# Output projections of five stages by Strassen's scheme in a hybrid gMLP and short-convolution trunk

## The edit

The output projections of s = 2 to 6 use the seven products too: the 16 row blocks of y and the two position blocks form the 2x2 split of y, and pairs of output rows that of w_out. VectorE makes four sums of y (t0 in the last tile, t1, t2 and t3 at the head of the projection), ScalarE seeds banks, and each e product is added to two rows of x. The sums of w_out are made once a layer on VectorE, one in each of the 16 tiles of s = 2, 3 and 6 (for layers 1, 2 and 3), stored to HBM, and loaded in pieces of 128x1024 into a ring of two weight slots; the unsummed pieces come on GpSimd's queue. The spatial weights (wsb) lend their room and are loaded again for s = 4 and 5. Apart from this, the last four quarters of x are asked for one by one between the first stores of weight sums instead of ahead of them.

```diff
@@ -64,6 +64,29 @@
 ROOT_BLOCKS = (4, 7)


+OUT_SEVEN = (2, 3, 4, 5, 6)
+JOBS = {2: 1, 3: 2, 6: 3}
+SPATIAL = (0, 4, 5)
+DUO = (("a1", 0), ("a1", 1), ("a2", 0), ("a2", 1), ("e", 0), ("e", 1), ("b1", 0), ("b1", 1),
+       ("b2", 0), ("c", 0), ("b2", 1), ("c", 1), ("b3", 0), ("b3", 1))
+PRODUCTS = tuple((part, 2 * d + u) for d in range(2) for part, u in DUO)
+WEIGHT_OF = {"a1": 0, "a2": 1, "e": 0, "b1": 1, "b2": 2, "c": 3, "b3": 3}
+RAW = ("a1", "a2", "b3")
+BANK_OF = {"a1": BA, "a2": BA, "e": BE, "b1": BB, "b2": BB, "b3": BB, "c": BC}
+OUTPUT_OF = {"a2": (0, 0), "c": (0, 1), "b3": (1, 0), "b2": (1, 1)}
+ROWS_AT = {5: 1, 6: 2, 7: 2, 8: 1, 9: 1, 10: 1, 11: 1, 12: 1, 13: 1, 14: 1, 15: 1, 16: 1, 17: 1, 18: 1}
+def finals():
+    nth = [0, 0]
+    for i, (part, m) in enumerate(PRODUCTS):
+        if part in OUTPUT_OF:
+            kk, tb = OUTPUT_OF[part]
+            yield i, part, m, 2 * m + kk, tb, nth[tb]
+            nth[tb] += 1
 def is_a(s):
     return STAGES[s][0] % 2 == 0
...
                     self.tile_end[s, "b", j] = (s, "b3", 1, j)
                 self.bank = 0
             self.last_y[s] = self.y_ops
+            if s in OUT_SEVEN:
+                self.stored_at[s] = list(self.stores)
+                f0, f1, f2 = self.order
+                self.ring[s] = (f0, f1)
+                self.order = [f2, f1, f0]
+                for part, m in PRODUCTS:
+                    self.take((s, "o", part, m), BANK_OF[part][m % 2])
+                self.tile_end[s, "ring", 0] = (s, "o", "b3", 3)
+                self.tile_end[s, "ring", 1] = (s, "o", "c", 2)
+                for _, _, _, _, tb, n in finals():
+                    self.norm(s, p * T + tb * TB, n)
+                continue
             if s < LAST:
                 for dp in range(4):
...
@@ -360,6 +398,13 @@
         hsum = [side[:, 8192 + i * 2048:8192 + (i + 1) * 2048].rearrange("p (k t) -> p k t", k=4) for i in range(4)]
         hq = [[hT[:, 4 * i:4 * i + 4, tb * TB:(tb + 1) * TB] for tb in range(2)] for i in range(2)]
         wbuf = [wslot[i][:, :] for i in range(NSLOT)] + [wextra, gslot]
+        t0_sb = side[:, 0:4096].rearrange("p (k t) -> p k t", k=8)
+        t1_sb = side[:, 4096:8192].rearrange("p (k t) -> p k t", k=8)
+        t3_sb = wsb[:, :].bitcast(BF16).rearrange("p (k t) -> p k t", k=8)
+        yq = [[y_sb[:, 8 * i:8 * i + 8, tb * TB:(tb + 1) * TB] for tb in range(2)] for i in range(2)]
+        moving = {"a1": yq[0][0], "a2": yq[1][0], "e": t0_sb, "b1": t1_sb, "b2": yq[0][1], "c": yq[1][1], "b3": t3_sb}
+        job_raw = wsb[:, :].bitcast(BF16)
+        job_out = [hT[:, 2 * i:2 * i + 2, TB:T] for i in range(2)]
         hraw = side[:, 0:8192].rearrange("p (k t) -> p k t", k=KD)
         sq_ring = side[:, 8192:16384]
...
+                if s in OUT_SEVEN:
+                    base = tsum_base(s)
+                    def product(i, ks, fresh):
+                        part, m = PRODUCTS[i]
+                        b, _ = N.psum[s, "o", part, m]
+                        W = piece(s, i).rearrange("p (k c) -> p k c", k=8)
+                        for k in ks:
+                            if part == "a2" and m < 2 and k >= 6:
+                                e.wait_ge(y_done, y_count(s, 8 + k, 0))
+                            n = e.matmul(banks[b][:, :], lhsT=W[:, k, :], rhs=moving[part][:, k, :], start=(fresh and k == 0), stop=(k == 7), skip_group_check=True)
+                        if 7 in ks:
+                            n.then_inc(full[b], 1)
+                    e.wait_ge(y_done, y_count(s, 13, 0))
+                    for i, (part, m) in enumerate(PRODUCTS):
+                        if i not in (2, 3):
+                            e.wait_ge(*piece_in(s, i))
+                        if part == "a1":
+                            bank_for((s, "o", "a1", m))
+                            product(i, range(8), True)
+                        elif part == "a2":
+                            if m == 0:
+                                for n in (2, 3):
+                                    e.wait_ge(*piece_in(s, n))
+                                    wait_emptied((s, "o", "a1", n - 2))
+                                    product(n, range(6), False)
+                                for n in (2, 3):
+                                    product(n, range(6, 8), False)
+                            elif m > 1:
+                                wait_emptied((s, "o", "a1", m))
+                                product(i, range(8), False)
+                        elif part == "e":
+                            bank_for((s, "o", "e", m))
+                            e.wait_ge(tsum_done, base + 2)
+                            product(i, range(8), True)
+                        elif part == "b1":
+                            wait_emptied((s, "o", "a1", m))
+                            e.wait_ge(tsum_done, base + 3)
+                            product(i, range(8), False)
+                        elif part == "b2":
+                            wait_emptied((s, "o", "b1", m))
+                            e.wait_ge(tsum_done, base + 4)
+                            product(i, range(8), False)
+                        elif part == "c":
+                            wait_emptied((s, "o", "b1", m))
+                            product(i, range(8), False)
+                        else:
+                            wait_emptied((s, "o", "b2", m))
+                            e.wait_ge(tsum_done, base + 5)
+                            product(i, range(8), False)
+                    continue
                 if s < LAST:
                     for k in range(KD):
                         dp, dd = k // 2, k % 2
...
@@ -1033,6 +1152,38 @@
                         e.activation(out=conv[:, :], in_=xcb[:, 2:T + 2], func=AF.Copy, scale=cst[:, w2:w2 + 1]).then_inc(tap2_done, 1)
                         if p == 0:
                             e.activation(out=halo[:, lb, j, :], in_=xcb[:, T:T + 2], func=AF.Copy).then_inc(halo_set, 1)
+                if s in OUT_SEVEN:
+                    def seed_b(m):
+                        a = wait_full((s, "o", "a1", m))
+                        b, n = N.psum[s, "o", "b1", m]
+                        e.wait_ge(emptied[b], n - 1)
+                        e.activation(out=banks[b][:, :], in_=banks[a][:, :], func=AF.Copy).then_inc(emptied[a], 1)
+                    def seed_c(m):
+                        b = wait_full((s, "o", "b1", m))
+                        c, n = N.psum[s, "o", "c", m]
+                        e.wait_ge(emptied[c], n - 1)
+                        e.activation(out=banks[c][:, :], in_=banks[b][:, :], func=AF.Copy).then_inc(emptied[b], 1)
+                    def square_of(fs):
+                        for _, part, m, k, tb, n in fs:
+                            wait_emptied((s, "o", part, m))
+                            square(s, p * T + tb * TB, TB, n, k)
+                    order = list(finals())
+                    seed_b(0)
+                    seed_b(1)
+                    square_of(order[0:2])
+                    seed_c(0)
+                    seed_c(1)
+                    square_of(order[2:6])
+                    seed_b(2)
+                    seed_b(3)
+                    square_of(order[6:10])
+                    seed_c(2)
+                    seed_c(3)
+                    square_of(order[10:16])
+                    continue
                 if s < LAST:
                     for k in range(KD):
                         for tb in range(NTB):
...
+            def t0_done(s):
+                return tsum_base(s) + 2
+            def t0_half(s, h):
+                n = ("uz", 6) if is_a(s) else ("b", KI - 2)
+                if h == 0:
+                    for name in sum_release(s, *n):
+                        wait_full(name)
+                    for r in range(2):
+                        e.wait_ge(sum_stored[r], N.stored_at[s][r])
+                    e.wait_ge(y_done, max(y_count(s, j, tb) for j in range(8) for tb in range(2)))
+                ks = slice(4 * h, 4 * h + 4)
+                e.tensor_tensor(out=t0_sb[:, ks, :], in0=yq[0][1][:, ks, :], in1=yq[0][0][:, ks, :], op=ALU.subtract).then_inc(tsum_done, 1)
+            def make_t1(s):
+                for r in range(2, 4):
+                    e.wait_ge(sum_stored[r], N.stored_at[s][r])
+                e.wait_ge(y_done, N.last_y[s])
+                e.wait_ge(tsum_done, t0_done(s))
+                e.tensor_tensor(out=t1_sb, in0=yq[1][1], in1=t0_sb, op=ALU.subtract).then_inc(tsum_done, 1)
+            def make_t2(s):
+                e.tensor_tensor(out=yq[0][1], in0=yq[1][1], in1=yq[0][1], op=ALU.subtract).then_inc(tsum_done, 1)
+            def make_t3(s):
+                e.wait_ge(tsum_done, t0_done(s) + 1)
+                if s in JOBS:
+                    for i in range(2):
+                        e.wait_ge(osum_stored[i], 8 * (job_sums(s) + 16))
```

(195 more changed lines are left out.)

15 lines of the change are left out of this document (9 added, 6 removed).

## The computation

```python
D_MODEL, BATCH, SEQ, DEPTH, D_INNER, CHUNK, A_GROUPS, CONV_W = 1024, 8, 2048, 4, 2048, 128, 8, 3

def mixer_a(h, w_in, v_norm_g, w_s, b_s, w_out):
    u, v, z = jnp.split(h @ w_in, 3, axis=-1)            # each (b, s, D_INNER)
    v = rmsnorm(v, v_norm_g)
    vc = v.reshape(b, s // CHUNK, CHUNK, A_GROUPS, D_INNER // A_GROUPS)
    ws = jnp.where(causal[None], w_s, 0)                 # (G, T, S), lower triangular
    mixed = jnp.einsum("gts,bnsgc->bntgc", ws, vc) + jnp.transpose(b_s)[None, None, :, :, None]
    y = u * mixed.reshape(b, s, D_INNER) * jax.nn.silu(z)
    return y @ w_out

def mixer_b(h, w_in, w_conv, w_out):
    bg, cg, xs, z = jnp.split(h @ w_in, 4, axis=-1)      # each (b, s, D_INNER)
    xp = jnp.pad(cg * xs, ((0, 0), (CONV_W - 1, 0), (0, 0)))
    conv = w_conv[0] * xp[:, 0:s, :]
    for k in range(1, CONV_W):
        conv = conv + w_conv[k] * xp[:, k:k + s, :]
    y = bg * conv * jax.nn.silu(z)
    return y @ w_out

def reference(x, ...):
    for i in range(DEPTH):
        h = rmsnorm(x, norm_g[i])
        x = x + (mixer_a if i % 2 == 0 else mixer_b)(h, ...)   # weights of layer i
    return rmsnorm(x, final_g)
```

## Baseline

| what | value |
|---|---|
| time, median of 3 runs | 1884.94 us |
| the profiled execution's own time | 1883.6 us |
| its span on the slowest core | 1882.0 us (8 cores: 1877.7 to 1882.0) |
| mean granted TensorE clock of the cores | 0.996 to 0.997 |
| TensorE busy | 1856.0 us, 99% |
| VectorE busy | 1435.6 us, 76% |
| ScalarE busy | 840.4 us, 45% |
| one load from HBM of two weight sums, 512 KB, to landing | 4.4 us (median of 108) |
| one store of them, 512 KB, to landing | 3.8 us (median of 108) |
| wait of VectorE's weight sums (L1140) for stores of earlier ones, from 20 to 190 us | 8.3 us (once) |
| one quarter of x, 1024 KB, to landing | 17.3 us (median of 8) |

### Profiler output for the unedited kernel

How to read it: one execution, slowest core, us unless ns; L and a number is a source line. 1 busy time by engine, 2 the same in 40 slices (tenths; PEclk the granted TensorE clock), 3 DMA queues, 4 the chain that set the end, 5 groups by cost and what they waited for, 6 DMA issues and landing times.

```text
span 1882.0 us, 31639 instructions; the slowest of 8 cores (1877.7 to 1882.0 us)
## 1 busy us (share of the span) xinstructions
PE 1856.0 (99%) x9116; PEld 870.3 (46%) x9116; DVE 1435.6 (76%) x2053; ACT 840.4 (45%) x1680; POOL 106.2 (6%) x198
## 2 busy tenths in 40 slices
PE   8899999999999999999999999999999999999998
PEld 4344444444444444444444444444444444444446
DVE  5599866776999866777768985577779997577765
ACT  6555456533444315444156543654244442444432
POOL 0000000000000000000000000010000000000000
PEclk9999999999999999999999999999999999999999
DMA  9867556654777836776556783665477776477772
GB/s 184 241 150 156 102 102 149 140 116 109 172 174 174 190 68 146 154 148 137 99 141 143 175 177 60 150 139 115 78 169 169 177 172 142 91 167 174 170 151 90
DMA packets 78565, 271.16 MB, mean 144 GB/s; under 512 B 7104, under 2 KB 27712, under 8 KB 66496
## 3 DMA queue, kind: packets, MB, share of 16 engines
q0 software_dynamic: 29984, 136.85, 44.5%
q1 hardware_dynamic: 48416, 132.29, 21.0%
HBM read 340.94 MB, written 65.01 MB: 216 GB/s over the span
## 4 chain that ended last, share of the span: by engine, by line
PE 93%; DMA 3%; SPq 1%; DVE 1%; issue 1%; ACT 1%; DVEq 0%; POOL 0%; ACTq 0%; POOLq 0%
PE bank L703 41%; PE bank L635 20%; PE bank L772 18%; PE bank L570 8%; PE bank L765 3%; PE bank L807 2%; PE bank L627 2%; DMA x_sb<-x 1%; DMA gx<-wt 1%; SPq L1522 1%; DMA sums<-side 1%; PE bank L800 0%; PE bank L512 0%; DVE x_sb L1177 0%; DVE x_sb L1443 0%
## 5 line engine op out<-in xcount | busy, mean ns | idle before, releaser
L703 PE MATMUL bank<-side 128*128 128x512 bf16 x1536 | 373.3, 379 | 0.0
L772 PE MATMUL bank<-y_sb,wslot 128*128 128x512 bf16 x1376 | 298.8, 379 | 0.0
L703 PE MATMUL bank<-hT,wslot 128*128 128x512 bf16 x1024 | 262.8, 379 | 0.0
L703 PEld LDWEIGHTS bank<-side 128*128 128x128 bf16 x1536 | 149.8, 98 | 181.5 <-issue 2.2
L772 PEld LDWEIGHTS bank<-y_sb,wslot 128*128 128x128 bf16 x1376 | 134.6, 98 | 162.4 <-issue 0.3
L1031 ACT ACTIVATE gx<-bank 128x512 f32<-128x512 f32 x128 | 76.6, 599 | 292.3 <-PE bank L703 292.3
L848 ACT ACTIVATE sq<-x_sb 128x512 f32<-128x512 f32 (+1 forms) x126 | 77.7, 619 | 284.0 <-DVE x_sb L1418 255.4
L635 PE MATMUL bank<-side 128*128 128x512 bf16 x768 | 182.8, 379 | 0.2 <-DVE bank L1283 0.2
L703 PEld LDWEIGHTS bank<-hT,wslot 128*128 128x128 bf16 x1024 | 99.9, 98 | 120.9 <-issue 1.0
L1418 DVE TENSOR_TENSOR x_sb<-bank,x_sb 128x512 f32<-128x512 f32 x112 | 77.2, 689 | 90.7 <-PE bank L772 72.6
L703 PE MATMUL bank<-side,wslot 128*128 128x512 bf16 x512 | 131.4, 379 | 0.0
(11 more groups left out here) (144 smaller groups left out, 2668.8 us busy)
## 6 DMA issues: line engine op xcount, KB each, us to landing
wslot<-wt POOLq DMA_DIRECT2D x83, 1024.0 KB, 10.8
sums<-side SPq DMA_DIRECT2D x108, 512.0 KB, 3.8
side<-sums SPq DMA_DIRECT2D x108, 512.0 KB, 4.4
wslot<-wt POOLq DMA_DIRECT2D x55, 512.0 KB, 7.0
wslot<-wt POOLq DMA_DIRECT2D x48, 256.0 KB, 7.9
x_sb<-x SPq DMA_DIRECT2D x8, 1024.0 KB, 17.3
gx<-wt POOLq DMA_DIRECT2D x7, 1024.0 KB, 10.2
out<-x_sb SPq DMA_DIRECT2D x9, 512.0 KB, 10.1
```

The costliest lines, as they stand in the source:

```text
L703: i = e.matmul(banks[b][:, :], lhsT=left[:, u, k, :], rhs=right[:, k, :], start=(fresh and k == 0), stop=(k == 3), skip_group_check=True)
L772: i = e.matmul(banks[b][:, :], lhsT=W[:, dd, c, :], rhs=y_sb[:, c, tb * TB:(tb + 1) * TB], start=(c == 0), stop=(c == KI - 1))
```

## Measured

Slower: a run takes 2.8% more time than it did.

The changed kernel takes 1936.67 us (median of 4 runs, 1935.59 to 1940.58) against 1884.93 us before: ratio 1.0277, 95% interval 1.026 to 1.0295. It is slower by 52 us where 23 us less was forecast. In this document, times of runs in which some cores show a lower clock are left out, and a kernel's time is the median of its other runs.

The account below looks back on a forecast made before the run. The prediction took TensorE as the bound from the first changed output projection to the last. Its terms: 1884.9 - 34.5 (products) + 7 (banks) + 2 (sums) + 10 (store and reload) - 7 (head) = 1862 us, range 1847 to 1875.

Parts of the forecast that it names:

- Seven products instead of eight: Five output projections: 224 matmuls of 0.216 us remain of 256, so each gives back 6.9 us, 34.5 us in all.
- VectorE's longer work makes TensorE wait for a bank: Five projections: VectorE's 51 us against TensorE's 48.4 us makes TensorE wait 1.5 us each, 7 us in five.
- The sums fit into VectorE's time in the tiles: Tiles ahead of the projections: one 0.68 us operation per tile, VectorE 187 of 194 us, perhaps 2 us lost.
- The forecast's own way to a slower kernel: Tiles of stages three and seven slip 1 us each, 32 us; VectorE-bound projections keep 15 us: 1900 us; slower's chance 0.05.
- The last sum's store and the load of the sums behind it: Projection starts: TensorE waits 4 us in stages three and seven, 2 us in stage four, 10 us in all.
- The head gives back 7 us: Head: TensorE's 7.0 us gap for a late seed goes, as x's last four quarters no longer precede the store.
- The rival: From the experiments: VectorE's added work and the traffic cost the time wherever they stand; no size or chance in the prediction.

## Looking back

### Why the prediction was wrong

The prediction was 1862 us, 1847 to 1875, and the kernel took 1936.7. **The main cause is the making of w_out's sums: the raw tiles of 1024 KB that the sums read arrive after the instruction that needs them (eleven of twelve), and the last sums' stores hold the queue that brings the loaded sums, in pieces of 256 KB, to the projections.** With the loads, sums and stores left out, and pieces of the same size still loaded, the kernel took 1882 us, 54.5 us less, and that is as much as the whole loss of 52 us against the kernel before. By the traces 38.3 us of it lie in the tiles of stages three and seven, and 12.6 in their projections. It is not the whole of the miss: that kernel is still 20 us over the forecast.

- **Seven products instead of eight give 6.9 us per projection: right.** Where nothing was late, in stages five and six, the projections took 48.4 and 48.7 us instead of 55.3.
- **VectorE's longer work makes TensorE wait for a bank, 7 us in five projections: the size was met by luck.** The forecast had 51 us of VectorE's work against 48.4 us of TensorE's; VectorE was busy 44.8 us of such a projection. TensorE's waits show none for VectorE inside the projections, but 2.9 us at the start of stage five and 1.3 us at that of stage seven, for a seed (a copy of one bank into the next) that ScalarE makes after squares waiting for VectorE's adds. Another 1.7 us each at the start of the projections of stages five and six are a wait for the bank of the root that ScalarE was still reading, which the first product now takes; that cause was read from the trace alone, and it is not VectorE's work.
- **The sums fit into VectorE's time in the tiles, with 2 us lost: this is the step that failed.** It weighed VectorE's busy time (187 of 194 us; it came to 184.4 in stage three) and put the landing of what the sums read at nothing. The raw tile was asked for behind another 1024 KB tile on the same queue and took 14.8 us to land (median), 20.2 us the first time, with the first sum of a group one 12 us tile after the room came free. VectorE stood 36.7 us for eleven of the twelve tiles, and TensorE 30.4 us behind VectorE's next bank operation. The tiles of stages three, four and seven lost 41.8 us. Lateness and not work did it: with all sums kept but the first two of each group of four one tile later, no sum waited for its tile, TensorE's 30.4 us became 11.6, and the kernel took 1919 us. With the last sum and the spatial reload moved as well, one core made all 16 sums of stage three without a wait for a transfer, in 196.0 us, 2 us more than before the change. The forecast's own way to a slower kernel, VectorE's work making each tile slip by 1 us, is not what happened: in stage three four waits of about 4 us held the loss.
- **The last sum's store and the load of the sums behind it cost 10 us: right in kind, too small.** TensorE waited 5.1, 10.5 and 5.0 us for the first pieces in stages three, four and seven, and with the slower clock behind them these projections took 26.6 us more than 48.4 each. I put 2 us on stage four, where the queue only had to get past the stores, but there the wait was the longest. With the last sum made a tile earlier the waits fell from 22.8 to 6.2 us and the time by 16 us; the projections of stages three and seven then took 49.4 us, but that of stage four 56.5, and still 57.7 with the sums and stores left out. So in stage four the stores are the smaller part: two 1024 KB loads for the next stage ran beside the pieces, which took 11.5 us to land instead of 4.1. No run moved those two loads.
- **Two places of the change were not priced at all.** The spatial weights lent their room and were loaded again for stages five and six; the reload stood ahead of the weight sums on SyncE's queue and waited for the projection's end, so TensorE stood 9.3 us at the start of stage six. With the reload behind the first four sums the time fell by 12 us (sums left out) or 17 us (sums rearranged). In stage five TensorE waited 2.6 us for VectorE, which itself waited 3.8 us for a weight tile; that part was read from the trace alone, as was the rest of stage five's 12.3 us, and 12 us of loss stayed there with the sums left out and the reload behind.
- **The head gives back 7 us, as the last quarters of x no longer stand ahead of the first stores of weight sums: right, a little more.** With that order of x alone the kernel before took 1875.7 us, 9.8 us less by the ratio 0.9948 (0.993 to 0.9966).
- **A wait of some microseconds costs more than itself.** Behind a 4.3 us wait the granted clock was 0.50 over a stretch of 2 us, and 0.66 and 0.92 in those around it; stage three's tiles, with 16.3 us of waits, lost 21.9 us. Behind a wait of 2.9 us at the start of stage five it was 0.50 over 2 us too. I had counted waits only. The Trainium skill, "TensorE: Matmul & The Clock Gate", Part 1, says that an idle array falls back to 1.2 GHz; the trace agrees, with the granted clock at 0.50 behind these waits and 7 matmuls in 2 us there against 10 in the next.

The rival was that VectorE's added work and the traffic are the cause wherever they stand. Its first half is refuted as the main cause: on the core that made the same sums in 196.0 us the tiles of stages three, four and seven lost 8 us together, not 41.8. The traffic is not cleared: with the sums, their end and the spatial reload all rearranged, and every transfer kept, the kernel took 1885.8 us, and without the sums 1870.4. So 15 us of the making stay on the slowest core, where VectorE waited for stores that land late (3.2 us at once in one of them); that these waits are the whole of the 15 us is not shown.

And the best of these kernels is still 28 us over the 1842 us (1884.9 - 34.5 - 8.8) that the seven products and the head alone would give: from stage three to the end of stage seven's projection its trace is only 5.5 us shorter than that of the kernel before, where 34.5 were to be had. By the stretches of its trace 12 of the 28 us lie in the tiles of stage five and 9 in the projection of stage four, where TensorE waited 5.7 us for pieces; no run took either away.

### What to carry to other kernels

When an engine gets work that reads a fresh load, price the landing of the load and the place in the program order first, and the engine's busy time last: 0.69 us of work held it for up to 5 us. On a queue that runs in program order, put a store or reload that waits for late work behind the loads that the next stage starts with. When the bound engine stands even 3 us, count the slower clock behind the wait as well.

### What the runs showed of the hardware

- Loads on different queues take longer side by side: 256 KB pieces on SyncE's queue took 11.5 us to land while two 1024 KB loads ran on GpSimd's, against a median of 4.1, and at the same place of the kernel without the sums and their stores, and with the spatial reload behind, the median of four was 18.8 us. The Trainium skill, "Trainium Kernel Development and Optimization", Key Constraints, says that the DMAs of all issuing engines run on the same 16 DMA engines and interleave; this row agrees.
- The lateness is not the same on every core. Spans ran from 1902.0 to 1934.4 us over the 8 cores of one execution of the changed kernel, and from 1871.5 to 1873.7 us with the order of x alone; the metric takes the slowest, so the waits of that core count, and they are longer than elsewhere: 36.7 us for raw tiles on the slowest core, 17.9 to 33.4 on the others.
